# Attention results turned by transposing DMAs instead of TensorE, with four buffers for the tiles and four banks for the scores

**Profiler page.** The page is one execution under the profiler, slowest core; times in us unless marked ns, Lnnn a source line. Parts: engine busy times, 40 slices in busy tenths (PEclk is TensorE's granted clock), DMA queues, the critical chain, the costliest instruction groups (busy, mean ns, idle before and its releaser), DMA issues.

```text
span 1957.5 us, 22821 instructions; the slowest of 8 cores (1950.5 to 1957.5 us)
## 1 busy us (share of the span) xinstructions
PE 1836.3 (94%) x9332; PEld 881.2 (45%) x9332; DVE 420.2 (21%) x812; ACT 329.6 (17%) x667; POOL 121.4 (6%) x147
## 2 busy tenths in 40 slices
PE   2559999889999999999999999999999999999998
PEld 2324544554444444443554444444444444444443
DVE  2313110332452121214562000000000010001024
ACT  4002111653210011111442000000000000001010
POOL 1000000100000000000010000000000000000000
PEclk9669999899999999999999999999999999999999
DMA  9999699866987777776769478766776655646857
GB/s 240 171 170 190 113 174 163 135 105 101 151 137 123 126 127 128 116 134 130 172 158 123 54 75 86 72 73 73 85 83 62 80 65 81 87 74 104 111 110 265
DMA packets 157943, 236.23 MB, mean 121 GB/s; under 512 B 7888, under 2 KB 120592, under 8 KB 153232
## 3 DMA queue, kind: packets, MB, share of 16 engines
q0 software_dynamic: 146080, 181.15, 66.1%
q1 hardware_dynamic: 10608, 45.22, 7.4%
q10 hardware_dynamic: 1152, 8.39, 1.1%
HBM read 394.89 MB, written 21.00 MB: 212 GB/s over the span
## 4 chain that ended last, share of the span: by engine, by line
PE 85%; DMA 10%; DVE 2%; issue 1%; ACT 0%; SPq 0%; DVEq 0%; ACTq 0%; POOLq 0%
PE bank L609 63%; PE bank L920 12%; DMA big<-w_ada 5%; PE bank L610 5%; DMA big<-x1s 1%; PE bank L590 1%; PE bank L602 1%; PE bank L777 1%; DMA big<-xin 1%; DMA ys<-big 1%; PE bank L662 1%; DMA big<-w_down 1%; DMA big<-w_o 1%; DMA x1s<-big 1%; PE bank L875 1%
## 5 line engine op out<-in xcount | busy, mean ns | idle before, releaser
L609 PE MATMUL bank<-big 128*128 128x512 bf16 x5818 | 1318.0, 378 | 9.3 <-DVE big L1387 4.5
L609 PEld LDWEIGHTS bank<-big 128*128 128x128 bf16 x5818 | 569.1, 98 | 684.7 <-issue 25.8
L920 PE MATMUL bank<-big 128*128 128x512 bf16 x1408 | 304.2, 379 | 2.8 <-DMA big<-w_down 1.6
L920 PEld LDWEIGHTS bank<-big 128*128 128x128 bf16 x1408 | 137.6, 98 | 169.4 <-issue 3.7
L1426 DVE TENSOR_TENSOR big<-bank,big 128x512 bf16<-128x512 f32 x88 | 60.8, 692 | 544.1 <-PE bank L610 538.3
L610 PE MATMUL bank<-big 128*128 128x512 bf16 x422 | 159.1, 377 | 0.0
L1102 ACT ACTIVATE big<-bank 128x512 f32<-128x512 f32 x88 | 52.5, 597 | 545.5 <-PE bank L610 545.5
L1057 ACT ACTIVATE big<-bank 128x512 bf16<-128x512 f32 x64 | 38.2, 597 | 292.2 <-PE bank L610 292.2
L1126 DVE COPY big<-bank 128x512 f32<-128x512 f32 x24 | 16.6, 691 | 269.8 <-PE bank L590 269.6
L1438 DVE TENSOR_TENSOR big<-bank,big 128x512 f32<-128x512 f32 x32 | 22.1, 690 | 239.5 <-ACT big L1109 231.1
L590 PE MATMUL bank<-big 128*32 128x512 bf16 x384 | 31.1, 453 | 35.1 <-DMA big<-w_ada 35.1
(11 more groups left out here) (138 smaller groups left out, 797.8 us busy)
## 6 DMA issues: line engine op xcount, KB each, us to landing
big<-w_ada POOLq DMA_DIRECT2D x24, 2048.0 KB, 18.3
big<-w_in POOLq DMA_DIRECT2D x18, 2048.0 KB, 27.3
big<-w_gate POOLq DMA_DIRECT2D x22, 1024.0 KB, 15.8
big<-w_up POOLq DMA_DIRECT2D x22, 1024.0 KB, 20.8
big<-w_down POOLq DMA_DIRECT2D x14, 1408.0 KB, 14.0
big<-xin SPq DMA_DIRECT2D x18, 1024.0 KB, 11.8
x1s<-big ACTq DMA_DIRECT2D x8, 1024.0 KB, 5.0
big<-x1s SPq DMA_DIRECT2D x8, 1024.0 KB, 12.2
```

Source lines behind the costliest of these rows:

```text
L609: T.matmul(ps, lhsT=lhs(k), rhs=rhs(k), start=(k == 0), stop=False)
L920: mm = T.matmul(ps[:, :], lhsT=actT[t // 4][:, k0 + k, (t % 4) * 128:(t % 4 + 1) * 128], rhs=w[:, k, :], start=(kk == 0 and k == 0), stop= ...
```

**Timings so far.**

- time, median of 3: 1963.34 us (1958.58 to 2171.06)
- profiled execution: 1958.56 us, its span 1957.5 us
- TensorE busy: 1836.3 us, 94% of the span
- VectorE, ScalarE busy: 21%, 17%
- DMA queue of the weights: 66.1% of the 16 DMA engines' span
- attention: 352 to 423 us of the span

**Task.**

```python
s = jnp.einsum('bqhd,bkhd->bhqk', qi, k).astype(jnp.float32) * ATTN_SCALE
p = jax.nn.softmax(s, axis=-1).astype(v.dtype)
o = jnp.einsum('bhqk,bkhd->bqhd', p, v)           # context queries; latent ones add window keys and a bias
...
m = jax.nn.sigmoid(ga) * (o_a @ P['w_pa']) + jax.nn.sigmoid(gb) * (o_b @ P['w_pb'])
```

**Modification.** The four turning matmuls and the VectorE copy of each unit go. SyncE issues four transposing DMAs per unit, each from a 128x128 bf16 part of `on` straight into qT, as soon as VectorE has normalised that part. There are four `on` tiles instead of two; the two new ones lie where the last staging tile of an earlier stage and the tail of the buffer are. Scores turn over banks 0, 1, 2 and 7. VectorE waits, from unit 4 on, for the transposes of the unit four back; the projection, its weights' load and ScalarE's third GELU wait for the last four units' transposes.

```diff
-        on = [bf(at, 512) for at in (130 * KB + 512, 114 * KB + 512)]
+        on = [bf(at, 512) for at in (130 * KB + 512, 114 * KB + 512, 206 * KB, 192 * KB + 512)]
...
+        def turned(eng):
+            for u in range(len(UNITS) - 4, len(UNITS)):
+                eng.wait_ge(f"oT{u % 4}", "in", u)
...
+            for u, (h, q0) in enumerate(UNITS):
+                for qt in range(4):
+                    sp.wait_ge("dve", "on", u, qt)
+                    S.dma_start(out=qT[:, h, q0 + qt * 128:q0 + (qt + 1) * 128], in_=on[u % 4][:, qt * 128:(qt + 1) * 128],
+                                transpose=True).then_inc(*tick(f"oT{u % 4}", "part", u, qt, n=16))
+                mark(f"oT{u % 4}", "in", u)
...
                 if key == ("wpa", 0):
-                    pool.wait_ge("dve", "oa", len(UNITS) - 1)
+                    turned(pool)
...
-                ps = bank(n % 3, "act", "exp", n)
+                ps = bank((0, 1, 2, 7)[n % 4], "act", "exp", n)
...
-            def o_transposes(u):
-                pe.wait_ge("dve", "on", u, 3)
-                ps = bank(7, "dve", "oa", u)
-                for qt in range(4):
-                    mm = T.matmul(ps[:, qt * 128:(qt + 1) * 128], lhsT=on[u % 2][:, qt * 128:(qt + 1) * 128], rhs=identb,
-                                  start=True, stop=True)
-                mm.then_inc(*tick("pe", "oT", u))
-
             for n in range(len(STEPS) + 2):
                 if n < len(STEPS):
                     scores(n)
                 if n >= 2:
                     weighted(n - 2)
-                    for u in range(len(UNITS) - 1):
-                        if n - 2 == LAST_STEP[u] + 5:
-                            o_transposes(u)
-            o_transposes(len(UNITS) - 1)
...
                         if br == 0:
-                            pe.wait_ge("dve", "oa", len(UNITS) - 1)
+                            turned(pe)
...
+                    if (si, t) == (0, 2):
+                        turned(act)
...
-                if u >= 2:
-                    dve.wait_ge("pe", "oT", u - 2)
+                if u >= 4:
+                    dve.wait_ge(f"oT{u % 4}", "in", u - 4)
+                if u == 3:
+                    dve.wait_ge("state2", "out", 14)
...
-                    V.tensor_scalar(out=on[u % 2][:, qt * 128:(qt + 1) * 128], in0=ob[qt // 2][:, qt % 2, 0:128],
+                    V.tensor_scalar(out=on[u % 4][:, qt * 128:(qt + 1) * 128], in0=ob[qt // 2][:, qt % 2, 0:128],
...
-            def o_out(u):
-                h, q0 = UNITS[u]
-                dve.wait_ge("pe", "oT", u)
-                V.tensor_copy(out=qT[:, h, q0:q0 + 512], in_=banks[7][:, :]).then_inc(*tick("dve", "oa", u))
```

More of the change, by code:

```diff
@@ L1269, in normalise @@
                     dve.wait_ge("dve", "rc", u, qt // 2)
-                    V.tensor_scalar(out=on[u % 2][:, qt * 128:(qt + 1) * 128], in0=ob[qt // 2][:, qt % 2, 0:128],
+                    V.tensor_scalar(out=on[u % 4][:, qt * 128:(qt + 1) * 128], in0=ob[qt // 2][:, qt % 2, 0:128],
                                     scalar1=r[:, qt:qt + 1], scalar2=None, op0=ALU.mult).then_inc(*tick("dve", "on", u, qt))
-            def o_out(u):
-                h, q0 = UNITS[u]
-                dve.wait_ge("pe", "oT", u)
-                V.tensor_copy(out=qT[:, h, q0:q0 + 512], in_=banks[7][:, :]).then_inc(*tick("dve", "oa", u))
             for u in range(len(UNITS)):
                 normalise(u)
-                o_out(u)
             ada(*AFTER_ATT)
```

**Estimate beforehand.** TensorE was taken to bound attention, though not full there: 8.6 us of waiting plus 3.5 us of turning matmuls make 12 us, so from 1961 the sum gave 1949 us, range 1941 to 1980.

**Effect.** The edit cost 1.2% of the run time.

The changed kernel takes 1984.65 us (median of 4, 1980.97 to 1987.29), the kernel before 1963.46 us beside it: a ratio of 1.0119, interval 1.0098 to 1.0139, so 21 us slower. In some executions of any kernel here the cores of one die run at a lower granted clock and take longer; ratios leave these out. The profiled execution took 1983.38 us. Its slowest core, core 0, spans 1982.3 us; the median of the cores is 1974.3 us, against 1953.8 us before.

A forecast was written before the change was run, and what follows sets the result against it.

The forecast's parts named there:

- What the matmuls and their waits cost: Attention on TensorE: 3.5 us of turning matmuls and 8.6 us waiting for VectorE go, 12 us, a head falling to 6.8 us.
- ScalarE does not stand in the way: Attention's exponentials: ScalarE needs under 6.8 us a head; part of TensorE's 2.7 us wait for it stays.
- The fourth score bank gives nothing: Attention's scores: no gain, since step n's scores already follow a wait for the exponential that frees a third bank.
- The price of the DMAs: 64 transposing DMAs of 32 KB in attention: four buffers hide landings of several us; each may take 0.85 us in its queue.
- everything later moves up whole: After attention: the work is TensorE's, so it starts earlier by the full 12 us gained.
- The other side: Attention: DMAs one by one at about 2 us, 8 us a unit, 101 us instead of 71, time 1991 us; no separate chance.

**Why the prediction was wrong.**

The prediction was 1949 us, 12 us faster, in a range of 1941 to 1980; measured were 1984.65 us, 1.2% slower and above the range. Attention is timed below from its first weighted-sum matmul to its last, and the stretch behind it from there to the last GELU of the GV tiles; both go by the medians over the 8 cores of where they start and end. A unit is 512 queries of one head, turned by four DMAs out of one `on` tile. In order:

- **What the matmuls and their waits cost: right, and a little short.** It added 8.6 us of TensorE waiting for VectorE and 3.5 us of turning matmuls to 12 us, and put a head at 6.8 us. With the 64 transposing DMAs left out, heads follow each other at 6.80 us (8.28 before), attention takes 55.8 us (66.2 before), the stretch from attention to the last GELU of the GV tiles 59.7 us (63.3 before), and the kernel 1944.88 us, 0.87% faster than before. The two stretches give back 14.0 us: on core 5, 2 us of the part behind attention is the last unit's turning, which the sum had, and 1.5 us is the clock, which it had not (granted clock 0.83 from 420 to 430 us before, at full without the turning). The times differ by 17 us; the rest is not explained.
- **ScalarE does not stand in the way: right.** The 72 full exponentials are busy 40.5 us with the turning left out, as before, and ScalarE waits for TensorE less than it did: 8.0 us ahead of them instead of 18.7. TensorE's wait for ScalarE ahead of the matmuls that clear the banks, of which a part was expected to stay, is 1.1 us instead of 2.7, with 2.4 us for VectorE beside it.
- **The fourth score bank gives nothing: borne out for attention.** Without any turning, attention takes 55.1 us over three banks and 55.8 us over four.
- **The price of the DMAs: this step failed.** The prediction took it that four buffers hide their latency and that they would keep within 0.85 us each in their queue, with no row for either. Neither held. This is the main cause of the loss: transposing DMAs come 1.25 us apart at best (SyncE is held 1.17 us by each), 5.0 us a unit where attention gives one every 3.4 us, and 3.8 us apart while weights stream, so VectorE waits 37.5 us for `on` tiles on core 5 and TensorE behind it. Attention takes 81.3 us, 15.1 us more than before and 25.5 us more than with the turning left out.
- **Both the rate of issue and the service beside the weights count.** With half of the DMAs attention takes 71.4 us, with all of them beside three weight slabs cut to a sixteenth 68.8 us, with both cuts 55.2 us. The cuts alone take off 9.9 us and 12.5 us, together 26.1 us, all that the DMAs had added. Halving eases both causes; plain copies of the same tiles, which hold SyncE half as long, ease the issue alone: attention takes 78.2 us (one run) and the stretch behind it 59.7 us. So over the 55.8 us without any DMA the issue costs 13.0 us with the slabs cut, the service beside the weights 22.4 us with plain copies, and both 25.5 us, for they overlap; behind attention the rate of issue is all.
- **The end of the backlog was not in the sum.** The prediction said that everything later moves up whole. But the last units' transposes land after attention (on core 5 at 458.5 us, attention ends at 433.1 us), and ScalarE's third GELU waits for them (7.0 us there), since one `on` tile lies where its output goes. The stretch to the last GELU takes 70.1 us instead of 63.3. That is the rate of issue: it is 70.5 us with the weight slabs cut as well, and 59.9 us with half of the DMAs. The projection that reads the turned results did not wait for the DMAs: the load of its weights starts at 561 us on core 5.
- **The other side was named, and the range stopped short of it.** It said that DMAs at 2 us each would make attention 101 us instead of 71, 30 us more, and the time 1991 us. The direction and the mechanism, waits for the buffers from unit 4 on, are what happened, at 1.25 and 3.8 us by turns. But attention grew by 15.1 us, half of that, and 6.8 us came behind it, which this rival did not have; that 1991 lies near 1984.65 is in part luck. The range ended at 1980 us, though nothing in the rows priced such a DMA.

The sum as measured: +15.1 us in attention, +6.8 us behind it, 21.9 us, beside 21.2 us in the times. Taken core by core before the median it is 15.0 and 5.2 us, beside 20.5 us between the median cores.

The Trainium skill, "DMA: Bandwidth & Descriptors", Rules for kernel authors, says that under 64 KB a transfer pays mostly overhead; the trace agrees, for DMAs of 32 KB back to back, with nothing beside them, move 26 GB/s where the weights' loads move 160 to 180. The Trainium skill, "Advanced Engine Details and Errata", X-Bar Transpose (TRN2), says that transpose DMAs are as fast as regular ones; for these tiles the measurement differs, since a plain copy of the same tile holds SyncE 0.54 us and the transposing one 1.17 us. Beside the weight stream, where both wait for service, they come close: attention took 78.2 us with plain copies and 81.3 us with transposing ones.

**What to carry to other kernels.**

Work that is taken from TensorE and given to a DMA queue needs two prices before it can be summed: the time between two such DMAs in a quiet queue, against the rate at which the kernel makes the tiles, and the same time while the weights stream. A few more buffers hide a latency, not a rate: once a unit costs more than its period, the backlog grows to the end and lands on whatever waits for the last one. So look at what waits, too. Here the projection that reads the results came 100 us after the last landing, and on core 5 only the reuse of the four tiles and the one tile under GV's output made anything wait. A tile for each of the 16 units, clear of GV, might have hidden the whole backlog; no run tried it.

**What the runs showed of the hardware.**

- Small DMAs starve beside a weight stream. Plain copies and transposing DMAs of 32 KB, 144 and 160 packets each, took up to 31.9 and 27.4 us to land on core 5 while the weights' packets of about 3.9 KB filled the engines. In such stretches both kinds of packets are served in equal numbers: 1054 and 1054 in 24 us beside transposing DMAs, 1245 small and 1244 large in 29 us beside plain copies, 1110 and 1111 in 25 us (385 to 410 us) with half of the transposing DMAs. So what a small DMA pays beside such a stream goes by its number of packets: 160 of them at 43.9 per us are 3.6 us, an estimate beside the 3.8 us measured. That the two kinds alternate one by one on each engine fits the counts, but no row shows it. The weights did not suffer: 3.92 MB in the 24 us, 163 GB/s, against 3.30 MB in 20 us, 165 GB/s, from 385 to 405 us in the kernel before.
- The backlog reaches the issuing engine: the issue of one transposing DMA took 6298 ns at the worst on core 5 instead of 1166, and of one plain copy 8532 instead of 544.
- While TensorE was starved its granted clock fell; what that added is not measured. Windows of core 5 of the changed kernel (window: us, busy us and instructions of each engine, granted clock, DMA share, GB/s):

```profile
370.00:380.00 10.00, 9.61 (x101) 7.02 (x99) 3.14 (x14) 8.76 (x18) 0.77 (x2) 1.00 1.05 177
380.00:390.00 10.00, 2.59 (x29) 1.79 (x26) 0.29 (x3) 3.27 (x8) 1.28 (x2) 0.80 1.05 162
390.00:400.00 10.00, 2.47 (x12) 1.30 (x12) 1.07 (x4) 1.19 (x2) 0.00 (x0) 0.50 1.06 179
400.00:410.00 10.00, 4.13 (x24) 2.67 (x24) 1.36 (x6) 1.15 (x3) 0.00 (x0) 0.50 1.15 169
410.00:420.00 10.00, 9.55 (x100) 6.82 (x97) 4.09 (x18) 8.62 (x18) 0.00 (x0) 1.00 0.13 26
```

  The clock is full (2.4 GHz) from 370 to 380 us and half of that (1.2 GHz) from 390 to 410 us; in the 10 us between, in which it fell, TensorE was busy 2.59 us. It is at full from 410 us, when the weights are done (26 GB/s) and TensorE is fed again, busy 9.55 us of 10.
- In the profiled run of the changed kernel core 0 took 101 us for attention, and from 340 to 500 us the packets of the transposing DMAs took 26.6% of the 16 engines' time there against 9.1% on core 5, for the same 10240 packets. In four executions core 0 was the slowest of the eight twice. Why it loses more is open.
